# DeltaNet stage of a hybrid decoder layer: other step durations in the plan that orders each engine's instructions

### Which function is being tuned?

```python
u = rms_norm(h, norm1_w) @ w_in                       # dq, dk, dv, dz, da, db | fq, fk, fv
cq, ck, cv = split(silu(causal_dwconv(concat(dq, dk, dv), dn_conv_w)))   # 4 taps
q, k, v = l2_norm(cq), l2_norm(ck), cv                # 4 heads of 128
g = -exp(a_log) * softplus(da + dt_bias); beta = sigmoid(db)
# gated delta rule, in chunks:
decay = exp(where(tril, cumsum(g)_i - cumsum(g)_j, -inf))
lower = where(strict, (k * beta) @ k.T * decay, 0)
sol   = triangular_solve(I + lower, [v * beta, k * beta * exp(g)])
intra = where(tril, q @ k.T * decay, 0)
# per chunk, one after the other:
v_new = value - k_cumdecay @ S
o     = q_dec @ S + intra @ v_new
S     = S * exp(g_last) + k_dec.T @ v_new
o_a = rms_norm(o) * silu(dz)
o_b = diff_attention(rope(rms_norm(fq)), rope(rms_norm(fk)), fv)
h = h + concat(o_a, o_b) @ w_out
u = causal_dwconv(rms_norm(h) @ w_up)                 # 3 taps
h = h + (silu(gate) * up) @ w_down
```

### Which lines change?

It replaces numbers in the list of steps. Two DVE steps are given longer durations: the scaling of a block's norm (`xn`) and the taps 1 to 3 of the convolution (`t1` to `t3`). The TensorE steps `ro`, `mT`, `q` 0 to 4, `r2` and `eb` are given shorter ones. Dependencies, ranks, banks, `late`, and the code of every step stay as they are; only the order on each engine and the choice of banks can come out otherwise.

```diff
-        step(("xn", b), "dve", 1290, at, [("xrs", b), ("xT", b - 2)])
+        step(("xn", b), "dve", 1430, at, [("xrs", b), ("xT", b - 2)])
...
             for j in range(1, 4):
-                step(("t%d" % j, tt, cc), "dve", 750 * f, at + 0.1, [("t%d" % (j - 1), tt, cc)])
+                step(("t%d" % j, tt, cc), "dve", 880 * f, at + 0.1, [("t%d" % (j - 1), tt, cc)])
...
-        step(("ro", c), "pe", 1300, at, [("g", tt), ("sy", tt), ("L0", c - 3)], ...)
+        step(("ro", c), "pe", 1150, at, [("g", tt), ("sy", tt), ("L0", c - 3)], ...)
...
-        step(("mT", c), "pe", 900, at + 0.3, [("L0", c), ("re", c - 3, 6)], ...)
+        step(("mT", c), "pe", 700, at + 0.3, [("L0", c), ("re", c - 3, 6)], ...)
...
-        step(("q", c, 0), "pe", 1500, at + 0.4, [("M0", c)], ...)
+        step(("q", c, 0), "pe", 1400, at + 0.4, [("M0", c)], ...)
...
         for r in range(1, 5):
-            step(("q", c, r), "pe", 1700, a, ready, ...)
+            step(("q", c, r), "pe", 1500, a, ready, ...)
...
         if own(c):
-            step(("r2", c), "pe", 1250, a, [("g", tt), ("sy", tt), ("in", c - 2)], ...)
+            step(("r2", c), "pe", 1150, a, [("g", tt), ("sy", tt), ("in", c - 2)], ...)
...
-            step(("eb", c), "pe", 1000, a, [("sx", tt), ("O", c - 3)] + q_in, ...)
+            step(("eb", c), "pe", 700, a, [("sx", tt), ("O", c - 3)] + q_in, ...)
```

More of the change, by code:

```diff
@@ L470, in build_program @@
         step(("kd", c), "dve", 690, at + 0.5, [("fr", c), ("sx", tt), ("S", c - 3)])
-        step(("ro", c), "pe", 1300, at, [("g", tt), ("sy", tt), ("L0", c - 3)], banks=[("core", [("E1", c)])])
+        step(("ro", c), "pe", 1150, at, [("g", tt), ("sy", tt), ("L0", c - 3)], banks=[("core", [("E1", c)])])
         step(("E1", c), "act", 1200, at + 0.1, [("ro", c), ("sy", tt), ("L0", c - 3)], table="exp")
@@ L474, in build_program @@
         step(("L0", c), "dve", 690, at + 0.2, [("kk", c), ("E1", c), ("q", c - 3, 6)])
-        step(("mT", c), "pe", 900, at + 0.3, [("L0", c), ("re", c - 3, 6)], banks=[("core", [("M0", c)])])
+        step(("mT", c), "pe", 700, at + 0.3, [("L0", c), ("re", c - 3, 6)], banks=[("core", [("M0", c)])])
         step(("M0", c), "act", 600, at + 0.3, [("mT", c), ("re", c - 3, 6)])
         step(("R0", c), "pool", 1300, at + 0.4, [("M0", c)])
-        step(("q", c, 0), "pe", 1500, at + 0.4, [("M0", c)], banks=[("core", [("me", c)]), ("core", [("le", c, 0)])])
+        step(("q", c, 0), "pe", 1400, at + 0.4, [("M0", c)], banks=[("core", [("me", c)]), ("core", [("le", c, 0)])])
         step(("me", c), "act", 600, at + 0.5, [("q", c, 0), ("R0", c)])
@@ L483, in build_program @@
             a = at + 0.5 + 0.3 * r
-            step(("q", c, r), "pe", 1700, a, ready, banks=[("core", [("ma", c, r), ("ra", c, r)]), ("core", [("rb", c, r), ("mb", c, r)]), ("core", [("le", c, r)])])
+            step(("q", c, r), "pe", 1500, a, ready, banks=[("core", [("ma", c, r), ("ra", c, r)]), ("core", [("rb", c, r), ("mb", c, r)]), ("core", [("le", c, r)])])
             step(("ma", c, r), "act", 390, a, [("q", c, r)])
@@ L499, in build_program @@
             a = at + 0.8
-            step(("r2", c), "pe", 1250, a, [("g", tt), ("sy", tt), ("in", c - 2)], banks=[("core", [("E2", c)])])
+            step(("r2", c), "pe", 1150, a, [("g", tt), ("sy", tt), ("in", c - 2)], banks=[("core", [("E2", c)])])
             step(("E2", c), "act", 1200, a + 0.2, [("r2", c), ("sy", tt), ("in", c - 2)], table="exp")
-            step(("eb", c), "pe", 1000, a, [("sx", tt), ("O", c - 3)] + q_in, banks=[("core", [("qd", c)])])
+            step(("eb", c), "pe", 700, a, [("sx", tt), ("O", c - 3)] + q_in, banks=[("core", [("qd", c)])])
             step(("qd", c), "dve", 690, a + 0.4, [("eb", c), ("O", c - 3)] + q_in)
```

### What did one profiled run look like?

The page is one execution under the profiler, slowest core; times in us unless marked ns, Lnnn a source line. Parts: engine busy times, 40 slices in busy tenths (PEclk is TensorE's granted clock), DMA queues, the critical chain, the costliest instruction groups (busy, mean ns, idle before and its releaser), DMA issues.

```text
span 2027.7 us, 41094 instructions; the slowest of 8 cores (2012.2 to 2027.7 us)
## 1 busy us (share of the span) xinstructions
PE 1752.1 (86%) x10572; PEld 964.7 (48%) x10572; DVE 1449.1 (71%) x2650; ACT 1405.7 (69%) x2478; POOL 363.6 (18%) x533
## 2 busy tenths in 40 slices
PE   3687887788878888798988888888897999999998
PEld 2456656556655667644432222222233555555554
DVE  3887887778778686523468888878746888697676
ACT  4877778687878786565679999999834444363343
POOL 2431332333424245210020000011001100010000
PEclk9778788899999988699989999999998999999999
DMA  8411010101010004052281000011079931242221
GB/s 196 61 66 64 2 64 12 53 2 64 2 53 1 23 1 76 11 134 82 63 127 23 1 1 1 1 38 17 11 184 238 190 101 63 94 110 74 88 90 53
DMA packets 67487, 128.42 MB, mean 63 GB/s; under 512 B 26306, under 2 KB 38594, under 8 KB 65220
## 3 DMA queue, kind: packets, MB, share of 16 engines
q1 hardware_dynamic: 42324, 86.43, 14.4%
q0 software_dynamic: 24944, 39.37, 11.1%
HBM read 110.57 MB, written 34.60 MB: 72 GB/s over the span
## 4 chain that ended last, share of the span: by engine, by line
PE 54%; DVE 14%; ACT 13%; issue 12%; DMA 4%; POOL 1%; SPq 1%; DVEq 1%; ACTq 0%; POOLq 0%
PE upps L1226 11%; PE downps L1238 7%; PE pO L1156 6%; PE projps L856 6%; ACT PT L1502 4%; PE slot L1135 4%; PE dfps L1074 3%; DVE acc L1625 3%; PE coreps L958 3%; PE coreps L972 2%; DVE PaP L1803 2%; PE dfv L1095 2%; DVE uacc L1865 1%; DMA xr<-xl 1%; DMA turn_in<-kTd 1%
## 5 line engine op out<-in xcount | busy, mean ns | idle before, releaser
L1502 ACT ACTIVATE PT<-slot 128x1024 bf16<-128x1024 f32 x368 | 343.7, 1051 | 8.3 <-PE slot L1135 5.1
L1554 ACT ACTIVATE uacc<-upps,pp_s 128x384 f32<-128x384 f32 (+1 forms) x264 | 165.2, 637 | 235.2 <-PE upps L1226 225.3
L1865 DVE SCALAR_TENSOR_TENSOR uacc<-upps,pp_s,uacc 128x384 f32<-128x384 f32 (+1 forms) x528 | 270.5, 569 | 21.0 <-ACT uacc L1554 20.8
L1156 PE MATMUL pO<-PT,Vd 128*128 128x512 bf16 (+3 forms) x832 | 243.3, 375 | 20.9 <-DVE raw L1815 19.6
L856 PE MATMUL projps<-xnT,wbuf 128*128 128x512 bf16 (+2 forms) x832 | 225.0, 422 | 4.4 <-ACT rsb L1340 1.6
L1625 DVE SCALAR_TENSOR_TENSOR acc<-stg,pp_s,acc 128x512 f32<-128x512 f32 (+1 forms) x252 | 217.4, 870 | 8.5 <-DVE acc L1625 0.5
L1803 DVE TENSOR_TENSOR PaP<-PaP,PT 128x1024 bf16<-128x1024 bf16 x240 | 175.5, 731 | 21.3 <-ACT PT L1502 2.0
L1135 PE MATMUL slot<-qTd,kTd 64*128 64x512 bf16 (+3 forms) x832 | 159.2, 375 | 26.2 <-ACT PT L1502 24.2
L1238 PE MATMUL downps<-Wd,act 128*128 128x512 bf16 x704 | 157.0, 384 | 3.7 <-DVE act L1875 3.4
L1226 PE MATMUL upps<-hnT,wup 128*128 128x386 bf16 (+1 forms) x1056 | 155.7, 309 | 2.1 <-DVE uacc L1865 2.1
L1135 PEld LDWEIGHTS slot<-qTd,kTd 64*128 64x128 bf16 x832 | 47.2, 93 | 198.6 <-issue 197.1
(11 more groups left out here) (243 smaller groups left out, 3311.1 us busy)
## 6 DMA issues: line engine op xcount, KB each, us to landing
out<-ht SPq DMA_DIRECT2D x48, 512.0 KB, 5.0
ht<-out SPq DMA_DIRECT2D x32, 512.0 KB, 4.0
xt<-xl SPq DMA_DIRECT2D x21, 512.0 KB, 4.0
xs<-xnT SPq DMA_DIRECT2D x8, 1024.0 KB, 3.9
wbuf<-w_in POOLq DMA_DIRECT2D x56, 128.0 KB, 3.9
xr<-xl SPq DMA_DIRECT2D x13, 512.0 KB, 5.6
Wd<-w_down POOLq DMA_DIRECT2D x22, 256.0 KB, 13.4
wup<-w_up POOLq DMA_DIRECT2D x16, 352.0 KB, 35.2
```

The costliest lines, as they stand in the source:

```text
L1156: ins = P.matmul(pO[:, m * 512 + off:(m + 1) * 512], lhsT=Vd[:, kb * 512 + hp * 128:kb * 512 + (hp + 1) * 128], rhs=PT[p % NPT][:, m * 512 ...
L1502: A.activation(out=PT[p % NPT][:], in_=slot(("S", p))[:], func=AF.Exp, scale=0.125).then_inc(at_act.sem, 1)
L1554: A.activation(out=uacc[n % 3][w][:, 0:N], in_=up_ps[(2 * n + w) % 6][:, 2:N + 2], func=AF.Identity, scale=pp[:, wc + 2:wc + 3], bias=pp[: ...
L1865: V.scalar_tensor_tensor(out=uacc[n % 3][w][:, 0:N], in0=up_ps[(2 * n + w) % 6][:, j:j + N], scalar=pp[:, wc + j:wc + j + 1], in1=uacc[n % ...
```

### How long did it take before?

| | |
|---|---|
| time, median of 3 runs | 2033.83 us |
| the profiled execution's own time | 2029.28 us |
| its span, slowest core (core 5) | 2027.7 us; the others 2012.2 to 2023.7 us |
| busy over the span | PE 86%, DVE 71%, ACT 69%, POOL 18% |
| chain that ended last | PE 54%, DVE 14%, ACT 13%, issue 12%, DMA 4% |
| PE lines of DeltaNet in that chain | L856 6%, L958 3%, L972 2% |
| taps of the convolution on DVE, L1625 | 217.4 us busy, 252 instructions |

### What was predicted before the run?

No single engine was taken to bound the DeltaNet stage of about 855 us; the rest was latency. A twentieth of TensorE's roughly 150 us idle time, about 7 us, was expected back, giving 2028 us, range 2012 to 2044.

### What happened to the run time?

Faster: a run takes 0.88% less time than it did.

The kernel after takes 2016.01 us (median of 4 runs, 2013.4 to 2018.29), the kernel before 2035.11 us beside it: a ratio of 0.9912, 95% interval 0.9896 to 0.9928 (the plain quotient of the two medians is 0.9906). It is 18 to 19 us faster.

What follows compares the result with a forecast made beforehand.

Steps and rivals of the forecast that it cites:

- the forecast gain: DeltaNet stage: about 7 us back from TensorE's idle time, all on the path, for 2028 us.
- the size called weakest: DeltaNet stage: an estimated twentieth of TensorE's idle time of about 150 us comes back, about 7 us.
- the step that the change can only move idle time: DeltaNet stage: no instruction removed or added, so only some 16 to 24 us in each 100 of TensorE can move.
- Both move towards the rows: Plan's loads: TensorE's falls by 47 us, VectorE's rises by about 35 us, both towards what the profile rows show.
- the longer number for the norm scaling: Scaling of a block: planned 1290 becomes 1430 with 1337 measured, so it is no nearer.
- TensorE's wait for what stands behind the taps: DeltaNet stage: additions and evictions that TensorE waits for should stand behind fewer late taps; no separate size.
- The way to a slower kernel: Greedy order groups steps worse (table changes, later chunk tail), plus the granted clock: some 10 us more, 2044 us; slower 0.31.
- The granted clock: At 0.83 to 0.95 it makes TensorE slower than the shortened numbers; part of the slower case's some 10 us.

### Why the direction was right and the gain more than twice the forecast

**The main cause.** It is the planned duration of one step: taps 1 to 3 of the convolution on VectorE. With that number alone raised from 750 to 880 ns, the kernel took 0.9907 (0.9876 to 0.9938) of the time of before, as much as the whole change (0.9912); with it lowered to 620 ns it took 1.0041 (1.0014 to 1.0067). The mean of the five kernels with taps at 880 (after, the taps alone, both VectorE durations alone, a 1% shuffle of all durations in two of these) is 0.9923; that of the four at 750 (before, two shuffles of it, the TensorE durations alone) is 0.9993. The difference is 0.70%, or about 14 us of the 18. The other 4 us lie within the spread of orders, about 7 us either way.

**What a longer planned tap does.** The taps themselves do not follow the plan: they take 889 ns in the mean with 620 planned, 888 with 880, and from 878 to 923 in the means of all eleven kernels. What gets shorter is the DeltaNet stage around them, by 14.0 us between the kernels at 750 and those at 880 (the mean of the cores with complete records, one execution of each kernel). TensorE's idle time has 5.0 us of this (178.7 to 173.7) and its busy time 9.0 (667.7 to 658.7). The busy part is the granted clock: TensorE's busy time multiplied by the clock granted during it is 580 to 586 us in all eleven kernels, while that clock is 0.871 in the mean at 750 and 0.885 at 880. Neither part alone separates the two groups (idle time is 181.0 us in the shuffle of the two VectorE durations and 173.7 with the TensorE durations alone); only their sum does.

How the order brings this about is argued, not shown. The plan sees other VectorE steps come ready while a tap is still running, and so puts more of them between the taps. Counted in the fixed orders, without the taps of other blocks, there are 1.6 other VectorE steps between the first and the last of the four taps of a channel block when 620 is planned, 2.0 before, 2.3 with 880 alone, 2.6 after. About five in six of these are additions and evictions of the triangular inverse, the chunks and the state, which TensorE and ScalarE wait for. Two pieces of the timelines are an example (start and duration in us). Before, an addition of the inverse stands behind two taps that take 2.64 us (GpSimd works beside them; two others shortly after took 1.61 us):

```profile
498.55 0.42 DVE L1664 TENSOR_TENSOR MR<-coreps,MR 128x256 fp32r<-128x256 f32 x1
498.88 2.64 DVE L1625 SCALAR_TENSOR_TENSOR acc<-stg,pp_s,acc 128x512 f32<-128x512 f32 x2
501.44 0.41 DVE L1669 TENSOR_TENSOR MR<-coreps,MR 128x256 fp32r<-128x256 f32 x1
```

After, at about the same time, single taps alternate with other steps:

```profile
500.28 0.68 DVE L1635 TENSOR_TENSOR vtok<-projps,beta 128x512 bf16<-128x512 bf16 x1
500.88 0.74 DVE L1625 SCALAR_TENSOR_TENSOR acc<-stg,pp_s,acc 128x512 f32<-128x512 f32 x1
501.53 0.68 DVE L1659 CAST L<-coreps 128x512 fp32r<-128x512 f32 x1
502.13 0.74 DVE L1625 SCALAR_TENSOR_TENSOR acc<-stg,pp_s,acc 128x512 f32<-128x512 f32 x1
502.79 1.11 DVE L1714 SCALAR_TENSOR_TENSOR S<-S,sc,coreps 128x128 f32<-128x128 f32 x4
```

No single wait was found that carries the gain, and the count does not explain it: the TensorE durations alone bring it to 2.4 for a ratio of 0.9967, and the shuffle of the two VectorE durations leaves it at 2.1 for 0.9924. So that the planned tap is the cause is shown; by which rearrangement it acts, and why these orders run under a higher clock, is not.

**Point by point.**

- The direction and the range were right: 2016 us lies in 2012 to 2044. The point, 2028 us, was not: it expected a gain of about 7 us where 18 to 19 were measured. The direction alone proves little: a 1% shuffle of all durations of before moved the time as far as the forecast gain, 6.5 us down in one draw and 7.5 us up in another.
- Two terms were off. One is the size called weakest, a twentieth of some 150 us of TensorE's idle time in the stage: on the six cores with complete records idle time fell from 182.5 to 170.1 us, 12.4 us or a fifteenth. The other is the step that the change can only move idle time: TensorE's busy time fell as well, from 666.6 to 659.6 us. The work did not change (busy time multiplied by the clock granted during it is 581.6 us before and 582.0 after); the clock granted while TensorE was busy rose from 0.873 to 0.882.
- "Both move towards the rows" was half wrong. TensorE's planned load fell by 47 us and VectorE's rose by 35, and only the second did anything that can be told from chance: with the TensorE durations alone the ratio is 0.9967, and a mere 1% shuffle of all durations of before gave 0.9968. With the taps at 880, the kernels with shorter TensorE durations (0.9912 and 0.9939) are no faster than those without (0.9907, 0.9934, 0.9924).
- That the longer number for the norm scaling brings nothing, since 1430 is no nearer to 1337 than 1290, fits: with the taps alone the kernel is no slower than with both (0.9907 against 0.9934).
- TensorE's wait for what stands behind the taps was expected to shrink. It did in after, from 21.1 to 4.9 us for the squares of the norms. But with the TensorE durations alone it fell just as far (6.7 us) for a ratio of 0.9967, and with the taps alone it stayed long (17.1 us in the mean of the cores) for 0.9907. The largest difference between two traces need not be where the gain is.
- The way to a slower kernel, a worse grouping of the steps, was real but small: 7.5 us up in one of two reshuffles. The four more table changes on ScalarE (1283 ns each, 5 us) are in after and did not cost the gain. The granted clock was expected to hold TensorE back; it worked the other way, as the 7.0 us of busy time above show.

**What stays open.** Whether a number near the mean is best, or any longer one does: with 1010 ns the ratio is 0.9934, within the spread of the orders at 880, and that order has 16 more table loads on ScalarE than before. Why the orders with longer taps ran, on average, under a higher clock is open too. And the plan's clock is no judge of small differences: walked with the durations of after, it put the first shuffle of before 4 us behind before, where DeltaNet ended 4.4 us earlier on the chip, and after 10.5 us ahead of the taps alone, which ended 1.9 us before it.

### What carries over to other kernels?

When a program computes its order from planned durations, look first for the step whose planned duration is too short on a busy engine that runs in order, and plan it with no less than its mean in the whole kernel, which need not be its time alone: here 880 and 1010 ns both gained, 620 lost, and one number was worth 0.7%. Such a change reshuffles everything, so measure the spread first, by scaling all durations by a per cent, and believe a difference only when several orders on each side keep it. A wait that shrinks in the trace is a suspect until one part of the change, alone, has moved both the wait and the time. And a change of order can move TensorE's busy time: multiply it by the clock granted during it before calling the difference work.

### What did the runs show of the hardware?

The old number was no slip: it is what a tap takes alone. In the records of before on core 5, 152 of the 241 taps of over 0.6 us overlap no tensor operation or cast of GpSimd and take 745 ns in the mean; the other 89 take 1149 ns, and the 56 of them with at least 0.6 us of overlap take 1362 ns. The mean of all is what the trace's group shows, about 890. The timeline of before has both kinds; GpSimd first, then VectorE:

```profile
498.30 2.67 POOL L1947 TENSOR_TENSOR sqb<-acc 128x512 bf16<-128x512 f32 x2 [1.06 <-ACT acc L1332]
...
509.74 1.16 POOL L1977 TENSOR_TENSOR rz<-zsT,rsO 128x512 f32<-128x512 bf16 x1 [0.59 <-ACT MR L1404]
```

```profile
497.88 0.75 DVE L1625 SCALAR_TENSOR_TENSOR acc<-stg,pp_s,acc 128x512 f32<-128x512 f32 x1
...
504.48 0.74 DVE L1625 SCALAR_TENSOR_TENSOR acc<-stg,pp_s,acc 128x512 f32<-128x512 f32 x1
...
510.01 1.44 DVE L1625 SCALAR_TENSOR_TENSOR acc<-stg,pp_s,acc 128x512 f32<-128x512 f32 x1
```

The tap at 510.01 begins while GpSimd's operation of 509.74 still has 0.89 us to run (509.74 + 1.16 - 510.01) and takes 0.70 us longer than the one at 504.48, which has none beside it.

The Trainium skill, page "SBUF — State Buffer", section "Who interferes with whom", says that a VectorE instruction with two inputs in SBUF contends with a GpSimd instruction that reads SBUF; its section "SBUF: two separate sides" says that the one that starts second waits until the first has finished. A tap reads `stg` and `acc`, both in SBUF, and the trace agrees to some 0.2 us: 0.89 us of the GpSimd operation were left, and the tap took 0.70 us longer.

Not expected either: the order alone changed how much of TensorE's work ran at which of its two clocks. Where the granted clock was full (2.4 GHz), a projection matmul of 512 columns began 216 ns after the one before it (median), and where it was half (1.2 GHz), 427 ns, in the traces of before, after and the taps alone at 880. Of the 768 such matmuls of the stage, 126 lie wholly at half clock before, 119 with the taps at 620, and about 65 after and with the taps alone at 880 (means of six cores); the other kernels lie between 73 and 92, whichever taps they plan.
